# Radix-16 Fourier mixing, full context rows in the experts, and a three-bit routing search

**Profiler page.** One profiled execution on the slowest core, in us unless ns is written; L12 is line 12 of the kernel. 1 busy time (PEld: TensorE's weight loads), 2 busy tenths in 40 slices (PEclk: granted clock), 3 DMA queues, 4 the chain that ended last, 5 costly groups with the idle time before them and its releaser, 6 DMA issues. The chain is left out here.

```text
span 2924.8 us, 45767 instructions
## 1 busy us (share of the span) xinstructions
PE 2616.3 (89%) x13577; PEld 2108.9 (72%) x13577; DVE 1862.4 (64%) x3378; ACT 1462.2 (50%) x2628; POOL 1252.1 (43%) x1155
## 2 busy tenths in 40 slices
PE   6999698899999999999999799931699999999990
PEld 3899556477877787878787588830588888888880
DVE  2444413788888888888888433358665656566553
ACT  1444202378777787877777522220154444444432
POOL 0333300377777787877778433230012121221214
PEclk8999899799999999999999899965599999999995
DMA  6222300000000000001000223330366867767637
GB/s 209 64 69 70 123 1 18 27 21 22 26 24 22 21 25 22 22 21 29 21 21 18 88 108 109 115 104 0 98 198 152 212 167 191 188 173 205 159 99 280
DMA packets 251668, 259.02 MB, mean 89 GB/s; under 512 B 20800, under 2 KB 213552, under 8 KB 251248
## 3 DMA queue, kind: packets, MB, share of 16 engines
q1 hardware_dynamic: 230400, 207.20, 23.2%
q0 software_dynamic: 10752, 38.05, 6.2%
q10 hardware_dynamic: 10352, 11.81, 1.1%
HBM read 201.13 MB, written 56.07 MB: 88 GB/s over the span
## 5 line engine op out<-in xcount | busy, mean ns | idle before, releaser
L129 POOL TENSOR_TENSOR probT_lo<-probT,probT_hi 128x512 fp32r<-128x512 f32 x640 | 819.9, 1291 | 253.6 <-ACT probT_hi L1307 209.3
L1111 DVE TENSOR_REDUCE chunk_max<-A_ps 128x1 f32<-128x512 f32 x640 | 436.8, 684 | 150.4 <-PE A_ps L1103 137.5
L1304 ACT ACTIVATE probT<-S_ps 128x512 f32<-128x512 f32 x640 | 382.6, 598 | 196.5 <-PE S_ps L1213 163.3
L1366 DVE TENSOR_TENSOR sum_ps<-sum_ps,probT 128x512 f32<-128x512 f32 x608 | 417.6, 687 | 11.2 <-ACT probT L1304 10.0
L1307 ACT CAST probT_hi<-probT 128x512 fp32r<-128x512 f32 x640 | 397.4, 621 | 22.0 <-PE O_ps L1253 1.7
L2036 POOL DMA_INDIRECT s_acc<-ys,idx x48 | 86.0, 1791 | 517.4 <-DVE ys L2150 517.4
L1103 PE MATMUL A_ps<-k_hi,q_hi 96*128 96x512 f32 x640 | 264.0, 416 | 12.6 <-DVE k_lo L129 7.6
L1251 PE MATMUL O_ps<-probT_hi,v_hi_lo 128*128 128x512 f32 x640 | 265.9, 416 | 0.0
L1211 PE MATMUL S_ps<-q_hi,k_hi 97*128 97x512 f32 x640 | 260.6, 407 | 4.2 <-issue 2.3
L1253 PE MATMUL O_ps<-probT_lo,v_hi_lo 128*128 128x512 f32 x640 | 255.5, 399 | 1.5 <-POOL probT_lo L129 1.5
L1212 PE MATMUL S_ps<-q_lo,k_hi 96*128 96x512 f32 x640 | 256.1, 400 | 0.0
(11 more groups left out here) (343 smaller groups left out, 6027.1 us busy)
## 6 DMA issues: line engine op xcount, KB each, us to landing
w_piece<-in_w_e_gate SPq DMA_DIRECT2D x64, 512.0 KB, 6.1
w_piece<-in_w_e_up SPq DMA_DIRECT2D x64, 512.0 KB, 6.6
w_piece<-in_w_e_down SPq DMA_DIRECT2D x64, 512.0 KB, 6.4
kpeT<-in_w_mod SPq DMA_DIRECT2D x32, 512.0 KB, 3.7
s_rows<-row SPq DMA_DIRECT2D x18, 520.0 KB, 2.9
s_acc<-kpeT SPq DMA_DIRECT2D x18, 512.0 KB, 2.6
z<-s_acc SPq DMA_DIRECT2D x18, 512.0 KB, 7.1
wm<-in_w_mod SPq DMA_DIRECT2D x8, 1024.0 KB, 11.8
```

The lines of the kernel that those rows point to most:

```text
L129: return eng.tensor_tensor(lo, src, hi.bitcast(F32), ALU.subtract)
L1111: nc.vector.reduce_max(mx[:, i, c:c + 1], A_ps[s % 2][:], AX.X).then_inc(max_done, 1)
L1304: nc.scalar.activation(prob[s % RING][:], S_ps[s % 2][:], ACT.Exp, scale=SCALE).then_inc(exp_done, 1)
L1366: ins = nc.vector.tensor_tensor(sum_ps[:], sum_ps[:], prob[s % RING][:], ALU.add)
```

**Starting point.**

| | us |
|---|---|
| median of three runs | 2924.41 (2923.05 to 2927.9) |
| profiled execution, its own time | 2926.63 |
| its span, first to last instruction | 2924.8 |
| busy of the span: PE, DVE, ACT, POOL | 2616.3, 1862.4, 1462.2, 1252.1 |

**Task.**

```python
def fourier_mix(f_in, w_fmix):
    f = f_in.reshape(B, T, FNET_GROUPS, FNET_CH).astype(jnp.float32)
    fr = jnp.fft.fft2(f, axes=(1, 3), norm='ortho').real.astype(f_in.dtype)
    return jnp.einsum('btgc,gcd->btgd', fr, w_fmix).reshape(B, T, FNET_W)

def expert_choice(h, w_router, w_e_gate, w_e_up, w_e_down):
    cap = CAP_FACTOR * n // N_EXPERTS            # 256 latent, 32 context tokens
    aff = jax.nn.softmax((h @ w_router).astype(jnp.float32), axis=-1)
    g, idx = lax.top_k(aff.transpose(0, 2, 1), cap)
    xs = h[b_idx, idx]
    hid = jax.nn.silu(xs @ w_e_gate) * (xs @ w_e_up)
    ys = (hid @ w_e_down) * g[..., None]
    return jnp.zeros_like(h).at[b_idx, idx].add(ys)
```

**Patch.**

**Fourier.** Instead of two levels of sums on DVE and POOL, DVE alone runs a full radix-16 step over the 16 latent tiles, 58 sums of 128x512 with constants folded into `scalar_tensor_tensor`, into 16 tiles that belong to residues of the frequency modulo 16. A residue then needs one tile (two where it is complex) and a table of 128 columns. Jobs are "ctx", (0, 8, 4), (2, 10) and (1, 5, 9, 13), again four of each. The tables shrink; three of them (`tab_four`, `tab_two`, `tab_one`) are built by ACT in 18 small copies. ACT now copies both P and Q. `combine` writes every 4th, 8th or 16th column, and for the last two kinds reads the residues interleaved, 128 columns apart. POOL only clears `w_fmix_blocks`, and SP loads `w_fmix` ahead of the tables.

**Routing.** Ten rounds find three bits each: seven candidates are compared at once, the comparison is not reduced on DVE but goes to PE tile by tile, 18 bf16 matmuls of 112 columns, and the largest kept candidate is found by one reduce.

**Experts.** Two POOL memsets clear the third part of both `rows` buffers, and every transpose is 128 by 128. `hidT` hi and lo stand in one tile, the context columns of both side by side, so that one matmul with 64 weight columns makes hi by hi and lo by hi; the second 32 partitions are copied down by ACT and added by DVE before the scaling. The split into `hidT` lo takes two instructions instead of one.

```diff
-            for i in range(HT):
-                pool.wait_ge(g_done, i + 1)
-                nc.gpsimd.tensor_tensor(F[:, CT + HT + i, :], F[:, CT + i, :], F[:, CT + HT + i, :], ALU.subtract)
...
+            for n in range(HT):
+                sub(x_tile(HT + n), x_tile(n), x_tile(HT + n), diffs)
+            combine(4)
...
+            plus(Y[1][0], G[:, 0, :], C8, x_tile(0), y_odd)
...
+            first, step = name[0], 16 // J
+            n = LAT // step
+            pick = lambda v: v[:, 0:n].rearrange("p (j k) -> p k j", j=J)
+            fold = lambda v: v.rearrange("p (k j) -> p k j", j=J)
...
+            def residue(i, r, q, cols, tab, j):
+                c, dst = jobs[i][1], pq_ps[q][i % 2][:, cols]
+                nc.tensor.matmul(dst, Y[r][0][:, c * P:(c + 1) * P], tab[:, q, j, :], start=True, stop=False)
+                return nc.tensor.matmul(dst, Y[r][1][:, c * P:(c + 1) * P], tab[:, (2, 0)[q], j, :],
+                                        start=False, stop=True)
...
+                    if c == 0:
+                        pe.wait_ge(tab1_built, 6)
+                        pe.wait_ge(y_odd, 8)
...
-        BITS = 30
+        BITS, RADIX_BITS = 30, 3
+        ROUNDS, NJ = BITS // RADIX_BITS, (1 << RADIX_BITS) - 1
...
+                for k, n0, n1 in runs:
+                    shape = [P, NJ, n1 - n0, NE]
+                    nc.vector.tensor_tensor(
+                        ge[:, :, n0:n1], AFF[:, n0:n1].unsqueeze(1).to_broadcast(shape),
+                        cand[:, :, k].bitcast(F32).unsqueeze(2).to_broadcast(shape), ALU.is_ge).then_inc(counted, 1)
...
+                c.link(nc.vector.tensor_reduce(cur[:], keep[:].rearrange("p j k e -> p k e j"), AX.X, ALU.max))
...
+                        for n in range(n0, n1):
+                            last = nc.tensor.matmul(n_ps[:, k * NJ * NE:(k + 1) * NJ * NE], ones[:], ge[:, :, n, :],
+                                                    start=(n in (0, CT)), stop=(n in (CT - 1, NT - 1)))
...
+            for s in two:
+                nc.gpsimd.memset(rows[s][:, 2, :], 0.0).then_inc(rows_zeroed, 1)
...
+                for h in two:
+                    act.wait_ge(y_done, NU * e + NU - 1 + h)
+                    wait_pos(act, y_summed, 2 * e + h - 1)
+                    nc.scalar.copy(y_lo[:, h * HD:(h + 1) * HD], y_ps[h][CAP_C:2 * CAP_C, :]).then_inc(ylo_copied, 1)
...
+                        nc.vector.tensor_tensor(y_lo[:, cols], y_ps[h][0:n, :], y_lo[:, cols], ALU.add)
...
-                    last = nc.tensor.transpose(xT_ps[b][:, c0:c0 + n], rows[s][0:n, i, k * P:(k + 1) * P],
-                                               ident[0:n, 0:n])
+                    last = nc.tensor.transpose(xT_ps[b][:, c0:c0 + P], rows[s][:, i, k * P:(k + 1) * P], ident[:])
...
+                            wide = lambda: nc.tensor.matmul(y_ps[h][0:2 * n, :], h_hl[:, f, c0:c0 + 2 * n], mv_hi,
+                                                            start=(f == 0), stop=(f == NF - 1))
+                            narrow = lambda: nc.tensor.matmul(y_ps[h][0:n, :], h_hi[:, f, c0:c0 + n], mv_lo,
+                                                              start=False, stop=False)
```

More of the change, by code:

```diff
@@ L691, in fourier @@
+        fout = t["fmixT"]
         jobs = []
         for c in range(FT):
[L693 to L697, removed]
+            jobs.append(("ctx", c, NC0))
         for c in range(FT):
-            cc = slice(c * P, (c + 1) * P)
-            jobs.append(("odd", [F[:, CT + HT + i, cc] for i in range(HT)], NO, lo(c, 1, 2), hi(c, 1, 2), (0, NO), "d"))
+            jobs.append(((0, 8, 4), c, 257))
@@ L754, in _ @@
[L754 to L758, removed]
+            combine(0)
+            add(G[:, 6, :], V(1), V(3), pairs)
+            sub(G[:, 7, :], V(1), V(3), pairs)
+            combine(1)
+            dve.wait_ge(pairs, 4)
+            dve.wait_ge(y_even, 4)
+            plus(Y[2][0], G[:, 7, :], C4, V(0), y_two)
+            plus(Y[2][1], G[:, 6, :], C4, V(2), y_two)
+            combine(2)
@@ L760, in _, with build @@
         @block.scalar
         def _(act):
[L762 to L765, removed]
+            def build(tab, J, e, up, down, built):
+                for half, (cos, sin) in enumerate((up, down)):
+                    part = slice(half * HC, (half + 1) * HC)
+                    cos, sin = (v.rearrange("p (m j e) -> p e j m", j=J, e=e)[:, 0] for v in (cos, sin))
+                    nc.scalar.copy(tab[:, 0, :, part], cos).then_inc(built, 1)
+                    nc.scalar.mul(tab[:, 1, :, part], sin, (1.0, -1.0)[half]).then_inc(built, 1)
+                    nc.scalar.mul(tab[:, 2, :, part], sin, (-1.0, 1.0)[half]).then_inc(built, 1)
@@ L803, in mix, with context, real_residue @@
                 last.then_inc(r_done, 1)
[L805 to L812, removed]
+            def context(i):
+                s, c = i % 2, jobs[i][1]
+                for q in two:
+                    for k in range(CT):
+                        last = nc.tensor.matmul(pq_ps[q][s][:, 0:NC0], X[:, k, c * P:(c + 1) * P],
+                                                r0[q][:, k, 0:2 * NC0 - 1:2], start=(k == 0), stop=(k == CT - 1))
+                    last.then_inc(pq_done[q], 1)
+            def real_residue(i, r, q, cols, table):
+                c = jobs[i][1]
+                return nc.tensor.matmul(pq_ps[q][i % 2][:, cols], Y[r][0][:, c * P:(c + 1) * P], table,
+                                        start=True, stop=True)
+            def residue(i, r, q, cols, tab, j):
[3 more added lines that the diff above has]
+                                        start=False, stop=True)
+            for i, (name, c, n) in enumerate(jobs):
                 for q in two:
```

297 lines of the change are left out of this document (210 added, 87 removed).

**Estimate beforehand.** Bounds: matmul time in Fourier and experts, a chain of small DVE steps in routing. Savings of 49 + 20 + 52 = 121 us from 2924.4 gave 2803 us; forecast 2788 to 2815 (0.58), range with single rivals 2786 to 2831.

**Effect.** The edit saved 4.6% of the run time.

The changed kernel takes 2789.76 us (median; 2788.48 to 2791.49) against 2924.72 beside it: a ratio of 0.954 (95% interval 0.953 to 0.955), 135 us less. Its profiled execution took 2788.48 us with a span of 2786.7.

A forecast was written before the change was run, and what follows sets the result against it.

The forecast's parts named there:

- DVE's chain to the last residue: Fourier stage: DVE's sums, copies, combines and 4 us waiting for ACT take 48.1 us, last residue ready at 390.8.
- The last four jobs: Fourier stage, PE after the last residue: four jobs of 16 products plus the mixes' halves, 23.1 us.
- the slow start: Fourier stage: after waiting, PE's 16 first products take 0.42 us each, not 0.24; 2.9 us more, added once.
- The tail: End of the Fourier stage: ACT's copy, two combines of 512 columns and 0.2 of signals, 2.6 us.
- The rival of a slow PE through these jobs: Fourier stage: PE stays at the lower clock in the last jobs, gain 29 instead of 49, 2823 us; chance 0.12.
- The round of 5.1 us: Routing search: one three-bit round takes 5.1 us, ten take 51 against 69.3 for 30 rounds, 18 us less.
- POOL's loss: Routing search: 15.7 us lost by DVE beside POOL's eight weight splits, forecast to stay unchanged.
- The loop's fewer turns: Routing search: the loop turns twice, not six times, so a third of 6 us goes.
- The context products: Experts: 8 context output matmuls fewer at 0.231 us, 1.85 us an expert, 29.6 us for 16 experts.
- The transposes: Experts: six full transposes take 0.69 us, 0.42 saved four times for each of 15 experts, 25 us.
- the 2.9 of costs: Experts: 1.6 us for the split of `hidT` low parts, 1.3 for the last expert's copy and sum.
- the rival that ends slower: Experts: a late index step makes PE wait for `hidT` at its third f; at 13 us delay 2931; chance 0.02.

**Why the prediction came out.**

**Fourier: 49 forecast, 51.7 found.** DVE's chain to the last residue was set at 48.1 us and took 46.6: a sum took 0.60 (0.62 forecast), the (0, 8, 4) combines 0.22 each (0.25), the wait for ACT 3.4 in all (4). The last four jobs took 23.7 us with the slow start inside, where 23.1 and 2.9 stood: only eight products were slow, 1.6 us, and the others took 0.22 instead of 0.24. The tail of 3.1 us (2.6 forecast) holds two combines of 0.96 (0.92). The rival of a slow PE through these jobs is out by the rows of 0.22 us.

**Routing: 20 forecast, 23.2 found.** The round of 5.1 us is 4.96, with the comparison 2.3 where 2.5 stood and PE's part 1.1 where 1.0 stood, so the rounds give 19.7, not 18. POOL's loss, left at 15.7, is 14.3. The loop's fewer turns are left with about 2, as forecast. That the loss is POOL's, the kernel with six splits moved shows.

**Experts: 52 forecast, 58.8 found** (57.0 with what came behind them, which the forecast's 52 counted in). The context products are worth 29.7 (29.6 forecast, 1.85 an expert; 1.80 by the rows). The transposes were mis-sized: 0.57 us for six and 0.08 at the product behind, where 0.69 stood, and undoing them costs 30.1, not 25. Of the 2.9 of costs the copy and sum at the end are there (1.8 behind the experts, 2.3 by the kernel with 24 products, for 1.3). The split low part costs less than its 1.6: the product that needs it starts 0.39 us behind the one before it (2358.88 to 2359.27), where the kernel before shows 0.33; that is 0.07 us in each of 16 experts, 1.1 in all. Together 29.7 + 30.1 - 1.1 makes 58.7.

**The sum.** All three terms were too small, by 2.7, 3.2 and 6.8 us, and none made up for another; 2789.76 lies at the lower end of the forecast's 2788 to 2815. That the median's 135 is so near the three stages' 133.7 is chance, since the stretch of the same code alone differs by up to 12 us between runs.

**The step that failed** is one that the total hides: the rival that ends slower was put at PE's third f, with 4.5 us to spare and 1.4 of it used, so 3.1 left. The change itself put the index step 0.8 us later (7.55 to 8.33), and 3.7 us are left at that place. But the kernels with delayed results show another place that waits first, the low part of the fourth `hidT` at the first output, with 1.1 to 1.3 us left, and another price: 3.4 us of wait in each of 15 experts cost 74 us, 22 for each us and not 15, as the clock fell behind the long wait, while 0.4 us cost 6.5 in all, 16 for each. The change leaves less room there than the prediction said, and its forecast did not depend on how much.

**What to carry to other kernels.**

A chain that an engine works off in order carries a delay on: look at every step that it feeds, the last too and not only the first, and count the slack there. Work added ahead of a wait fills that wait first, so measure the delay that arrives, not the work that was added: of 5.6 us of added steps 4.5 arrived. Where two engines hold each other up, moving work from one to the other helps only at a time when the other has none. A narrow operand is not a cheap one: of PE's transposes the full ones were cheaper, and twice the output rows in one product cost nothing (0.234 us a product with 64 and 32 weight columns, 0.231 with 32).

**What the runs showed of the hardware.**

Two 32-row transposes among six cost 0.46 us more than full ones. Six two-input steps on DVE made one gather issue on POOL 5.7 us longer. PE's waits of 0.8 and 2.6 us in an expert cost half as much again in products at the lower clock (PE busy 696 us without them, 722 with them, for the same matmuls); waits of 0.4 us cost nothing beyond themselves. Combines of 512 columns with strided reads and writes took 0.96 us, contiguous ones 0.61. A stretch with the same code, most of it attention, took from 1458.7 to 1470.5 us.
